# Gathering each expert's rows by index tables instead of through slot buffers in DRAM

## The chip, the cores and the metric

The kernel runs on one core of one Trainium2 chip. The metric is the device time of one execution in microseconds (us), taken as the median of several runs.

## The reference, cut to what matters

One decoder layer: four kinds of attention over 1024 tokens of width 1024, an output projection, a mixture of 64 experts with two experts per token, and a final norm. All arrays are float32. The expert part, which the change is about, computes:

```python
hf = h.reshape(t, d)                                   # 1024 x 1024
aff = sigmoid(hf @ router_w); sel = aff + router_b     # 1024 x 64
_, e_idx = top_k(where(in_best_group, sel, -1e30), 2)  # two experts per token
gate = take(aff, e_idx); gate = gate / sum(gate)
# order the 2048 (token, choice) rows by expert, in blocks of rows
out = (silu(xb @ w_gate[e]) * (xb @ w_up[e])) @ w_down[e]
y = zeros.at[row_tok].add(out * row_gate[:, None])     # sum of a token's two rows
x = x + g_m * y; return rms_norm(x, norm_final_g)
```

Each expert has three weight matrices of 1024 x 512, 1024 x 512 and 512 x 1024.

## The kernel before, in words

The program is a chain of blocks; each block has one instruction list per engine, and a new block begins when all engines have ended the one before. Semaphores written out by hand set the order within a block. First come the input projections, then the attention block (`attend`, from line 1609), the output projection (line 779), the router (line 933), the expert loop (line 1260), a block for experts with more than 128 rows (line 1447, which runs no expert on this input), and the final sum and norm (line 1530).

**Attention.** Six mixers run one after the other, each in jobs of eight score tiles. SP loads a job's queries and keys (`load_job`, line 1652), GpSimd (POOL) makes the bias tile (line 1750), PE computes scores (line 1777), transposes and values. At the head of every mixer but the first, POOL also writes zeros to the DRAM buffers: 33 transfers of 512 KB in all (lines 1723 and 1728), seven at most at one mixer's head.

**Router.** VectorE (DVE) normalises the eight row tiles into `xn`; PE transposes them (line 973) and multiplies by the router's weights (line 982). DVE picks two experts per token into the one-hot array `hot`, and PE counts, for every row, the rows ahead of it that go to the same expert (lines 988 to 990). From this DVE makes each row's slot in a list sorted by expert (`row_slot`, line 1090); POOL then scatters `xn` to the DRAM buffer `slots_in`, 16 indirect DMAs of 128 rows (line 957). DVE goes on with the tables for blocks past 128 rows (lines 1093 to 1121). SP has by then loaded weights for expert 0 and one matrix of expert 1.

**Expert loop.** An expert with more than 64 rows ("full") has a tile of 128 rows by 1024. One with up to 64 rows ("half") has its 64 rows cut at the middle, the two halves of 512 columns one above the other in 128 partitions. POOL loads the rows from `slots_in` (line 1347, two DMAs per expert, always 64 or 128 whole rows; what lies past the expert's last row belongs to its neighbour and its results are overwritten later). PE transposes (line 1162), DVE applies the shift and scale (lines 1208 and 1210), PE multiplies by gate and up (lines 1175 full, 1178 half), ScalarE (ACT) and DVE form the activation, PE multiplies by down (lines 1195, 1197), DVE writes `oe` (lines 1234, 1236), and ACT stores it to `slots_out` (line 1377). SP streams the weights, two sets of buffers: gate and up of expert n+2 are asked for when PE has ended gate and up of expert n (line 1266), down when down of n has ended (line 1272).

**End.** POOL gathers each token's two rows from `slots_out` (line 1545, 16 indirect DMAs through three pairs of buffers), DVE adds them to `x1` with their gates (line 1570), ACT squares, DVE scales (line 1562), SP stores.

Of the kernel before, what the change touches and what calls it, by code (L numbers as in the profile page):

```python
# [18 lines left out]
I32 = mybir.dt.int32  # L19
U32 = mybir.dt.uint32  # L20
# [45 lines left out]
IN_ROWS = 2 * T + EB  # L66
NOV_T = 16
NOV = (2 * T - 1) // (EB + 1)
OUT_ROWS = IN_ROWS + NOV * EB
# [36 lines left out]
def build(nc, x, c, ada_w, ada_b, norm_attn_g, norm_moe_g, norm_final_g, w_in, w_out,  # L106
# [10 lines left out]
    slots_in = dram("slots_in", [IN_ROWS, D])  # L117
    moe_rows = dram("moe_rows", [2, D])
    slots_out = dram("slots_out", [OUT_ROWS, D])

    with ctx:
# [8 lines left out]
        then = Chain(nc.gpsimd, sem("s_pool"))  # L130
        bank = ctx.enter_context(nc.psum_tensor("bank", [P, 8, 512], F32))
# [14 lines left out]
        row_slot = sb("row_slot", [P, NT, 2], I32)  # L146
        row_out = sb("row_out", [P, NT, 2], I32)
        starts = sb("starts", [1, NE], I32)
# [24 lines left out]
        zeros = squares  # L173
# [28 lines left out]
        s_zfill = sem("s_zfill")  # L202
# [364 lines left out]
        with nc.Block() as block:  # L567
# [179 lines left out]
        zeros = at_("zeros", [P, D])  # L747
# [4 lines left out]
            first_map=first_map, spare=spare, pool_spare=pool_spare, nil=nil, zeros=zeros, slots_in=slots_in, slots_out=slots_out, s_zfill=s_zfill, y=y, v_tok=v_tok, kc_t=kc_t, vc=vc, nsa_gate=nsa_gate, neg_lam=neg_lam,  # L752
# [123 lines left out]
        wu = [e_("wu0", [P, DC, DF])]  # L876
        wd = [e_("wd0", [P, FC, D])]
        gate_v = exp_w_gate[0].rearrange("e (p k) f -> e p k f", k=DC)
# [6 lines left out]
        h2_t = r_("h2_t", [P, DC, T])  # L885
        rw = r_("rw", [P, DC, NE])
        rb = r_("rb", [P, NE])
        aff = r_("aff", [P, NT, NE])
# [7 lines left out]
        hot = r_("hot", [P, 2, NT, NE])  # L896
        both = r_("both", [P, NT, NE])
        tiles_before = r_("tiles_before", [P, NT + 1, NE])
        before = r_("before", [P, NT, NE])
        tmp = r_("tmp", [P, NT, NE])  # L900
        iota_e = r_("iota_e", [P, NE])
        iota_g = r_("iota_g", [P, NE])
        steps = r_("steps", [P, 8])
        counts = r_("counts", [P, NE])
        cmp8 = r_("cmp8", [P, NE, 8])
        first = r_("first", [P, NE])
        ov_row = r_("ov_row", [P, NE])
        ovn = r_("ovn", [P, NE])
        ov_end = r_("ov_end", [P, NE])
        ov_base = r_("ov_base", [P, NE])  # L910
        ones_row = r_("ones_row", [P, NE])
        iota_b = r_("iota_b", [1, NOV_T])
        ended = r_("ended", [1, NOV_T, NE])

        begun = h2_t[0:1, 0, :].rearrange("p (b e) -> p b e", e=NE)
        over_f = r_("over_f", [1, 2 * NOV_T + 1])
        rank = r_("rank", [P, NT, 8])
        slot_f = r_("slot_f", [P, NT, 2])
        s_ld4 = sem("s_ld4")
        s_g6 = sem("s_g6")  # L920
# [1047 lines left out]
```

## Time and profile before

| | us |
|---|---|
| runs | 2334.33, 2342.02, 2364.62 |
| median | 2342.02 |
| profiled execution, its own time | 2348.56 |
| its span in the trace | 2346.9 |
| mean granted PE clock | 0.886 |

PE is busy for 81% of the span, DVE 36%, ACT 16%, POOL 10%. In the page's 40 slices the 16 DMA engines are 90% or more busy from the 21st to the 38th slice, which is the expert loop, and at most half busy in most slices ahead of it. A busy share is an average over stages with different limits, so each stage is read by itself. A row of a timeline gives the start, the length, the engine, the line, the operation with its tiles, and in brackets how long the engine had been idle and what ended the wait. "DMA share" is the mean busy share of the 16 DMA engines. "q1" is the queue that SP issues to, "q0" POOL's, "q10" ACT's.

### The profile page before, as it was taken

Reading aid. Unit: us, or ns where it says so; the run is one execution under the profiler, and the core shown is the slowest. Engines: PE = TensorE matmul, PEld = TensorE weight load, DVE = VectorE, ACT = ScalarE, POOL = GpSimd, SP = SyncE. Lnnn points to the kernel's source line nnn. Section 1 sums busy time; section 2 is a strip of 40 time slices with the busy share of each in tenths; the row PEclk is TensorE's granted clock in tenths of the full one; section 3 lists DMA queues with packets and bytes.
Section 4 is the critical chain, followed back from the end, with each engine's and each line's share of the span. In section 5 each row is a group of like instructions: output and inputs, shape, how many; then the busy total and the mean of one; then the engine's idle time right before and its main releaser. Section 6 shows DMA issues by size and latency. Waiting matters only on the chain. (4 is left out here: it accounts for less than half of the span.)

```text
span 2346.9 us, 37111 instructions
## 1 busy us (share of the span) xinstructions
PE 1893.2 (81%) x12207; PEld 1187.0 (51%) x12208; DVE 851.4 (36%) x2089; ACT 385.3 (16%) x961; POOL 225.6 (10%) x339
## 2 busy tenths in 40 slices
PE   4999999489999997986187777887888877988871
PEld 4455579367667785435044444444544544544530
DVE  2211210367535576124623223333233222333335
ACT  1100000067635574101000000000000000000002
POOL 0200000123101220000300000000000000000003
PEclk9999999589669698995589898999899988999995
DMA  6844200234723665003479999999999999999986
GB/s 223 306 159 157 81 36 1 47 85 138 196 57 108 153 146 172 0 12 146 184 281 396 393 398 384 392 400 393 399 399 395 407 398 391 397 377 383 392 353 220
DMA packets 137329, 583.98 MB, mean 249 GB/s; under 512 B 18652, under 2 KB 47444, under 8 KB 120852
## 3 DMA queue, kind: packets, MB, share of 16 engines
q1 hardware_dynamic: 103864, 483.61, 56.4%
q0 software_dynamic: 23136, 80.03, 10.0%
q10 hardware_dynamic: 10240, 19.14, 2.2%
q8 instruction: 56, 0.92, 0.2%
q14 instruction: 33, 0.27, 0.0%
HBM read 518.96 MB, written 63.77 MB: 248 GB/s over the span
## 5 line engine op out<-in xcount | busy, mean ns | idle before, releaser
L1178 PE MATMUL bank<-wg,xe_t 128*64 128x256 f32 x1760 | 255.3, 454 | 136.9 <-DMA wu<-in_exp_w_up 135.3
L1178 PEld LDWEIGHTS bank<-wg,xe_t 128*64 128x64 f32 x1760 | 166.8, 165 | 245.3 <-issue 208.6
L1197 PE MATMUL bank<-wd,act_t 128*64 128x512 f32 x880 | 203.5, 603 | 60.8 <-ACT act_t L1230 60.8
L1208 DVE TENSOR_TENSOR xe_mid<-bank,gain_half 128x512 f32<-128x512 f32 x55 | 38.0, 692 | 562.8 <-PE bank L1162 562.8
L352 PE MATMUL bank<-x,win 128*128 128x512 f32 x480 | 209.2, 593 | 1.9 <-ACT x L389 1.9
L1214 ACT ACTIVATE act_h<-bank 128x256 f32<-128x256 f32 (+1 forms) x64 | 26.5, 414 | 1063.0 <-PE bank L1178 781.1
L1178 PE MATMUL bank<-wu,xe_t 128*64 128x256 f32 x1760 | 200.3, 379 | 0.0
L1178 PEld LDWEIGHTS bank<-wu,xe_t 128*64 128x64 f32 x1760 | 142.6, 137 | 47.3
L1347 POOL DMA_DIRECT2D xe<-slots_in x128 | 67.0, 524 | 1009.2 <-PE bank L1162 995.5
L1834 ACT ACTIVATE probs<-probs,low 128x128 f32<-128x128 f32 (+3 forms) x224 | 148.6, 664 | 40.8 <-DVE low L1892 38.5
L1197 PEld LDWEIGHTS bank<-wd,act_t 128*64 128x64 f32 x880 | 70.1, 138 | 158.8 <-issue 158.8
L352 PEld LDWEIGHTS bank<-x,win 128*128 128x128 f32 x480 | 90.7, 191 | 109.1 <-issue 106.4
L1794 PE MATMUL bank<-ident,probs 128*128 128x128 f32 x788 | 142.2, 301 | 3.5 <-ACT probs_t L1848 3.5
L1814 PE MATMUL bank<-vb,probs_t 128*64 128x64 f32 x3024 | 139.5, 238 | 0.0
L1814 PEld LDWEIGHTS bank<-vb,probs_t 128*64 128x64 f32 x3024 | 111.5, 146 | 37.8 <-issue 36.6
L1777 PE MATMUL bank<-ka,qb 128*128 128x512 f32 (+3 forms) x272 | 115.0, 443 | 19.3 <-DMA neg_slope<-in_neg_slopes 11.0
L1222 DVE RECIPROCAL act_h<-act_h 128x256 f32<-128x256 f32 (+1 forms) x64 | 126.6, 1978 | 2.2
L1848 ACT COPY probs_t<-bank 128x128 f32<-128x128 f32 (+3 forms) x224 | 100.0, 446 | 145.0 <-PE bank L1794 143.9
L793 PE MATMUL bank<-wo,y_t 128*128 128x512 f32 x256 | 110.3, 593 | 1.7 <-DVE y_t L858 0.9
L1794 PEld LDWEIGHTS bank<-ident,probs 128*128 128x128 f32 x788 | 101.4, 156 | 19.9 <-issue 7.0
L369 PE MATMUL bank<-win,x 128*128 128x256 f32 (+4 forms) x640 | 98.7, 317 | 0.0
L1892 DVE CUSTOM_DVE_ANT_0 probs<-bank,bias 128x640 f32<-128x640 f32 (+8 forms) x160 | 98.3, 614 | 0.0
(298 smaller groups left out, 2045.1 us busy)
## 6 DMA issues: line engine op xcount, KB each, us to landing
wg<-in_exp_w_gate SPq DMA_DIRECT2D x64, 2048.0 KB, 18.7
wu<-in_exp_w_up SPq DMA_DIRECT2D x64, 2048.0 KB, 24.7
wd<-in_exp_w_down SPq DMA_DIRECT2D x64, 2048.0 KB, 25.3
ada<-in_ada_w SPq DMA_DIRECT2D x24, 1024.0 KB, 5.9
slots_out<-zeros POOLq DMA_DIRECT2D x32, 512.0 KB, 6.7
qk_rows<-xt POOLq DMA_DIRECT2D x28, 512.0 KB, 3.6
xe<-slots_in POOLq DMA_DIRECT2D x110, 128.0 KB, 6.8
slots_out<-oe ACTq DMA_DIRECT2D x110, 128.0 KB, 7.5
```

The costliest lines, as they stand in the source:

```text
L352: mm = pe.matmul(bank[:, 4 + i % 2, :], win[:, k, c0:c0 + P], ht[:, k, half * 512:half * 512 + 512], start=(k == 0), stop=(k == DC - 1))
L369: mm = pe.matmul(bank[:, 6 + b, at:at + w], ht[:, k, t * P:(t + 1) * P], win[:, k, c0:c0 + w], start=(k == 0), stop=(k == DC - 1))
L793: mm = pe.matmul(bank[:, 2 + 2 * (t % 2) + half, :], y_t[:, k, t * P:(t + 1) * P], wo[:, k, half * 512:half * 512 + 512], start=(k == 2), ...
L1178: mm = pe.matmul(gate_up[buf][h * HB:(h + 1) * HB, i, 0:DF // 2], rows_of_chunk(k, full), w[:, k, h * DF // 2:(h + 1) * DF // 2], **ends)
L1197: mm = pe.matmul(bank[half * HB:(half + 1) * HB, DOWN, :], flat[:, at:at + HB], w, **ends)
L1222: dve.reciprocal(h, h).then_inc(sems[1], 1)
L1777: mm = pe.matmul(o, qb[b][:, queries], ka[b][:, keys], start=True, stop=m.is_diff)
L1794: mm = pe.transpose(bank[:, 4 + j // 4, j % 4 * P:(j % 4 + 1) * P], probs[:, k % 4, j * P:(j + 1) * P], ident[:, :])
L1814: mm = pe.matmul(bank[q, 6 + i % 2, 0:HD], probs_t[:, i % 2, j, q], vb[b][:, first + j, :], start=(j == 0), stop=(j == nb - 1))
L1834: act.activation(p, p, ACT.Exp, bias=low[:, i:i + 1], scale=-1.0, accum_out=total[:, i:i + 1]).then_inc(s_exp, 1)
L1848: act.copy(probs_t[0:kw, i % 2, 0:min(nb, 4), :].rearrange("p a b -> p (a b)"), bank[0:kw, 4, 0:w]).then_inc(s_cp0, 1)
L1892: dve.tensor_tensor_reduce(out=probs[:, k % 4, 0:w], in0=s, in1=add, scale=-1.0, scalar=neg_sink[:, b:b + 1] if m.is_swa else HUGE, op0=AL ...
```

## The change

The DRAM buffers `slots_in` and `slots_out` go, and with them the zero fills and POOL's and ACT's plain DMAs per expert. `xn` is stored in token order to `xn_rows` by eight DMAs of 512 KB as its tiles are made. Each row has a code, its token (plus one) for reading and its token and choice (plus one) for writing. POOL multiplies the one-hot of experts by the codes, DVE makes a one-hot of the row's place within its expert, and 16 matmuls sum the products into a table of 128 places by 64 experts, twice (for reading and for writing); a 17th matmul gives the table for half tiles. A place without a row gets an index past the end, which the indirect DMA leaves out. In the expert loop POOL copies one column of the table and issues one indirect gather (`xe` from `xn_rows`) and one indirect scatter (`oe` to `expert_out`) per expert; `oe` has two buffers. A half tile's index takes rows of 512 columns. `expert_out` holds a token's two rows side by side, so the end reads it in eight plain DMAs, all at once into a buffer for all tiles.

```diff
-    slots_in = dram("slots_in", [IN_ROWS, D])
+    xn_rows = dram("xn_rows", [T, D])
-    slots_out = dram("slots_out", [OUT_ROWS, D])
+    expert_out = dram("expert_out", [2 * T, D])
...
-                    pool.dma_start(slots_in[2 * T:IN_ROWS, :], zeros[:, :]).then_inc(s_zfill, 16)
-                    for row in range(filled, min(filled + 7 * P, OUT_ROWS), P):
-                        pool.dma_start(slots_out[row:row + P, :], zeros[:, :]).then_inc(s_zfill, 16)
...
                 sp.dma_start(wg[1][:, :, :], gate_v[1]).then_inc(s_gu[1], 16)
+                sp.dma_start(wu[1][:, :, :], up_v[1]).then_inc(s_gu[1], 16)
...
                 for t in range(NT):
-                    for j in range(2):
-                        pool.indirect_dma_start(
-                            out=slots_in, out_offset=bass.IndirectOffsetOnAxis(ap=row_slot[:, t, j:j + 1].bitcast(U32), axis=0),
-                            in_=xn[:, t, :], in_offset=None).then_inc(s_scat, 16)
-                pool.wait_ge(s_scat, 16 * 2 * NT)
+                    pool.wait_ge(s_xn4, t + 1)
+                    pool.dma_start(xn_rows[t * P:(t + 1) * P, :], xn[:, t, :]).then_inc(s_xst, 16)
+                for j in range(2):
+                    pool.wait_ge(s_hot, j + 1)
+                    for c in range(2):
+                        pool.tensor_tensor(hot_codes[:, j * NT:(j + 1) * NT, c, :], hot[:, j, :, :],
+                                           codes[:, j, :, c].rearrange("p (t a) -> p t a", a=1).to_broadcast([P, NT, NE]),
+                                           ALU.mult).then_inc(s_codes, 1)
...
+                pe.wait_ge(s_codes, 4)
+                for n in range(2 * NT):
+                    if n % NT == 0:
+                        pe.wait_ge(s_slot_hot, n // NT + 1)
+                    mm = pe.matmul(bank[:, 5, 0:2 * NE], slot_hot[:, n, :], hot_codes[:, n, :, :].rearrange("p c e -> p (c e)"),
+                                   start=(n == 0), stop=(n == 2 * NT - 1))
...
+                for j in range(2):
+                    link(dve.tensor_tensor(tmp[:, :, :].rearrange("p t e -> p (t e)"), bank[:, 3, :],
+                                           hot[:, j, :, :].rearrange("p t e -> p (t e)"), ALU.mult))
+                    link(dve.reduce_sum(rank_f[:, j, :], tmp[:, :, :], AX_X))
+                    for t in range(NT):
+                        last = dve.tensor_scalar(slot_hot[:, j * NT + t, :], iota_r[:, :], rank_f[:, j, t:t + 1], None, ALU.is_equal)
+                    last.then_inc(s_slot_hot, 1)
...
+        def gather_rows(pool, index, buf, full, done):
+            rows = table_rows(xn_rows, full)
+            pool.indirect_dma_start(
+                out=xe[buf][:, 0:rows.shape[1]], out_offset=None, in_=rows,
+                in_offset=bass.IndirectOffsetOnAxis(ap=index[:, :].bitcast(U32), axis=0),
+                bounds_check=rows.shape[0] - 1, oob_is_err=False).then_inc(done, 16)
...
+                for n in range(3):
+                    gather(n, n % 2)
+                with pool.Fori(0, NE // 2 - 2) as it:
+                    gather(it * 2 + 3, 1)
+                    scatter(it * 2, 0)
+                    gather(it * 2 + 4, 0)
+                    scatter(it * 2 + 1, 1)
...
-                        act.wait_ge(s_out5, n * 32 + 32)
-                        act.wait_ge(s_oe_v, n + 2)
-                        for rows, tile in halves(slots_out, start, full, oe):
-                            act.dma_start(rows, tile).then_inc(s_out5, 16)
...
                 products(0, 0)
+                gates()
...
+                pairs = expert_out.rearrange("(t p j) d -> t p (j d)", p=P, j=2)
                 for t in range(NT):
+                    sp.dma_start(rows_ab[:, t, :, :].rearrange("p j d -> p (j d)"), pairs[t]).then_inc(s_xr[t], 16)
```

DVE between the router's counts and the first expert, before (the rows for blocks past 128 rows follow):

```order
L1075 COPY before<-bank 128x512
L1076 COPY counts<-bank 128x64
L1078 SCALAR_TENSOR_TENSOR first<-ones_row,counts 128x64
L1079 TENSOR_TENSOR first<-first,counts 128x64
L1080 CAST starts<-first 1x64
L1081 CAST sizes<-counts 1x64
L1088 TENSOR_TENSOR keep<-before,first 128x512
L1065 TENSOR_TENSOR tmp<-hot,keep 128x512
L1066 TENSOR_REDUCE slot_f<-tmp 128x8
L1065 TENSOR_TENSOR tmp<-hot,keep 128x512
L1066 TENSOR_REDUCE slot_f<-tmp 128x8
L1090 CAST row_slot<-slot_f 128x16
```

and after (`h_t` at line 1094 is the one-hot of places, which shares that array's memory; the rows from line 1101 wait for PE's tables, and two like the last follow):

```order
L1090 TENSOR_TENSOR tmp<-bank,hot 128x512
L1092 TENSOR_REDUCE rank_f<-tmp 128x8
L1094 TENSOR_SCALAR h_t<-iota_r,rank_f 128x128 x8
L1090 TENSOR_TENSOR tmp<-bank,hot 128x512
L1092 TENSOR_REDUCE rank_f<-tmp 128x8
L1094 TENSOR_SCALAR h_t<-iota_r,rank_f 128x128 x8
L1097 COPY counts<-bank 128x64
L1098 CAST sizes<-counts 1x64
L1101 COPY slot_codes<-bank 128x128
L1103 TENSOR_SCALAR pad_full<-slot_codes 128x128
L1104 SCALAR_TENSOR_TENSOR idx_full<-slot_codes,pad_full 128x128
L1107 TENSOR_SCALAR pad_half<-bank 128x128
```

The slots went, the one-hots and the tables came, and the gates and the tables for large experts moved behind the first expert's products (`gates()`).

POOL at the start of the expert loop after the change, for expert 0 (`ix_in` is one column of the table):

```order
L1346 MEMSET xe 128x1024 x2
L1260 TENSOR_LOAD sizes
L1260 ISA x2
L1261 COMPARE_AND_BRANCH
L1356 COPY ix_in<-idx_full 128x1
L1239 TENSOR_TENSOR pool_idle<-ones 128x1
L1246 DMA xe<-xn_rows,ix_in 128x1024
```

Before, two register loads and two plain DMAs stood in this place; now two memsets, a copy, a one-column operation and one indirect DMA.

## Rows read from the trace of the kernel before

**Rows 1.** Windows, expert loop: length, busy PE, PEld, DVE, ACT, POOL, clock, DMA share, GB/s
```profile
1200.00:2270.00 1070.00, 858.82 (x5054) 486.58 (x5054) 338.96 (x434) 50.07 (x123) 62.76 (x120) 0.93 1.01 394
```

**Rows 2.** DMA, 1200 to 2280 us: queues (packets, MB, share of 16 engines), then issues
```profile
q1 hardware_dynamic: 50901, 389.24, 91.2%
...
q0 software_dynamic: 6277, 17.83, 5.8%
...
q10 hardware_dynamic: 9920, 18.62, 4.5%
...
slots_out<-oe ACTq DMA_DIRECT2D x106, 128.0 KB, 7.6
...
slots_out<-oe ACTq DMA_DIRECT2D x18, 256.0 KB, 8.0
```

**Rows 3.** Waits, 1200 to 2270 us: waiter, releaser, us in total, times, longest us
```profile
POOL xe L1347 <- PE bank L1162: 972.9, 60, 27.2
...
PE bank L1178 <- DMA wu<-in_exp_w_up: 132.7, 35, 7.4
```

**Rows 4.** Timeline, router to second expert: start us, us, instruction [idle before, its releaser]
```profile
1127.79 0.69 DVE L1075 COPY before<-bank 128x512 f32<-128x512 f32 x1 [0.18 <-PE bank L990]
...
1133.69 1.47 POOL L957 DMA_INDIRECT slots_in<-xn,row_slot  x1 [80.47 <-DVEq L1091]
...
1161.03 0.17 DVE L1397 COPY gain_half<-moe_perm 128x8 f32<-128x8 f32 x1 [10.99 <-PEq L933]
...
1162.93 1.17 POOL L1347 DMA_DIRECT2D xe<-slots_in  x2 [7.81 <-issue]
...
1167.99 1.97 PE L1162 MATMUL bank<-ident,xe 128*128 128x128 f32 x8 [40.30 <-DMA xe<-slots_in]
...
1189.65 0.35 SPq L1266 DMA_DIRECT2D wg<-in_exp_w_gate  x1
```

**Rows 5.** Timeline rows that give prices of single operations
```profile
1068.27 12.99 PE L982 MATMUL bank<-rw,h_t 128*128 128x64 f32 x64 [0.95 <-issue]
...
1130.28 0.69 DVE L1065 TENSOR_TENSOR tmp<-hot,keep 128x512 f32<-128x512 f32 x1
...
1144.82 0.43 DVE L1117 TENSOR_SCALAR before<-before 128x512 f32<-128x512 f32 x1
...
577.72 1.03 POOL L1739 TENSOR_TENSOR vb<-v_tok,nil 128x512 f32<-128x512 f32 x1
...
571.84 0.96 POOL L1720 MEMSET zeros<- 128x1024 f32 x1
```

**Rows 6.** Attention stage: three timeline rows, then one window (columns of rows 1)
```profile
573.72 3.69 POOL L1728 DMA_DIRECT2D slots_out<-zeros  x7
...
588.38 0.47 PE L1777 MATMUL bank<-ka,qb 128*128 128x128 f32 x1 [3.38 <-DMA sink<-in_swa_sinks]
...
788.83 0.47 PE L1777 MATMUL bank<-ka,qb 128*128 128x128 f32 x1 [2.49 <-DMA neg_slope<-in_neg_slopes]
...
590.00:594.00 4.00, 4.00 (x36) 3.55 (x35) 1.46 (x6) 1.46 (x5) 0.00 (x0) 0.50 1.05 214
```

**Rows 7.** Timeline of the end; third row: waits for slots_out, us and times
```profile
2296.59 1.14 ACTq L1377 DMA_DIRECT2D slots_out<-oe  x2
...
2302.12 1.01 POOL L1545 DMA_INDIRECT row_a<-slots_out,row_out  x1 [70.79 <-PEq L1530]
...
2309.03 1.28 DVE L1570 SCALAR_TENSOR_TENSOR x<-row_a,row_gate,x 128x1024 f32<-128x1024 f32 x1 [12.67 <-DMA row_b<-slots_out,row_out]
...
  DVE x L1570: 15.6, 4
...
2342.61 1.28 DVE L1562 SCALAR_TENSOR_TENSOR x<-x,rs,g_fin 128x1024 f32<-128x1024 f32 x1
```

**Rows 8.** DMA issues of the whole run: count, KB each, median us to landing
```profile
slots_in<-xn,row_slot POOLq DMA_INDIRECT x16, 4.4
...
ada<-in_ada_w SPq DMA_DIRECT2D x24, 1024.0 KB, 5.9
```

More of the change, by code:

```diff
@@ L875, in build @@
         wg = [e_(f"wg{i}", [P, DC, DF]) for i in range(2)]
-        wu = [e_("wu0", [P, DC, DF])]
+        wu = [e_(f"wu{i}", [P, DC, DF]) for i in range(2)]
         wd = [e_("wd0", [P, FC, D])]
+        aff = e_("aff", [P, NT, NE])
+        hot = e_("hot", [P, 2, NT, NE])
+        tmp = e_("tmp", [P, NT, NE])
+        counts = e_("counts", [P, NE])
+        steps = e_("steps", [P, 8])
+        ones_row = e_("ones_row", [P, NE])
+        iota_b = e_("iota_b", [P, NOV_T])
+        iota_r = e_("iota_r", [P, EB])
+        codes = e_("codes", [P, 2, NT, 2])
+        rank_f = e_("rank_f", [P, 2, NT])
+        ov_base = e_("ov_base", [P, NE])
+        idx_full = e_("idx_full", [P, 2, NE], I32)
+        idx_half = e_("idx_half", [P, 2, NE], I32)
         gate_v = exp_w_gate[0].rearrange("e (p k) f -> e p k f", k=DC)
@@ L1072, in _ @@
-                for j in range(2):
-                    link(dve.tensor_tensor(row_gate[:, :, j], rank[:, :, j], rank[:, :, 2], ALU.mult))
-                dve.wait_ge(s_pre, 1)
-                link(dve.tensor_copy(before[:, :, :].rearrange("p t e -> p (t e)"), bank[:, 3, :]))
-                link(dve.tensor_copy(counts[:, :], bank[:, 4, 0:NE]))
-                link(dve.tensor_tensor_scan(first[:, :], ones_row[:, :], counts[:, :], 0.0, ALU.mult, ALU.add))
-                link(dve.tensor_tensor(first[:, :], first[:, :], counts[:, :], ALU.subtract))
@@ L1080, in _ @@
-                dve.tensor_copy(starts[:, :], first[0:1, :]).then_inc(s_starts, 1)
-                dve.tensor_copy(sizes[:, :], counts[0:1, :]).then_inc(s_starts, 1)
-                wide_e = lambda ap: wide(ap, [P, NT, NE], "p (a e) -> p a e", a=1)
-                def slots(o, table):
-                    for j in range(2):
-                        pick(o[:, :, j], table, j)
-                link(dve.tensor_tensor(keep[:, :, :], before[:, :, :], wide_e(first[:, :]), ALU.add))
-                slots(slot_f, keep[:, :, :])
@@ L1151, in build @@
         s_oe_v = sem("s_oe_v")
-        s_out5 = sem("s_out5")
+        s_out5 = [sem(f"s_out5{i}") for i in range(2)]
+        s_clean = sem("s_clean")
+        s_ix_in = sem("s_ix_in")
+        s_ix_out = sem("s_ix_out")
         gate_up = [bank[:, 2 * i:2 * i + 2, :] for i in range(2)]
@@ L1338, in _, with gather @@
             def _(pool):
-                def load_rows(n, b):
-                    start = row_start(pool, n)
+                for i in range(2):
+                    pool.memset(xe[i][:, :], 0.0).then_inc(s_clean, 1)
+                pool.wait_ge(s_clean, 2)
+                def gather(n, b):
                     def stage(full):
@@ new lines, in _ @@
+                    there(dve.reduce_sum(block_no, ov_steps[:, :, :], AX_X))
+                    there(dve.scalar_tensor_tensor(out=inside, in0=block_no, scalar=-float(EB), in1=both_ranks, op0=ALU.mult, op1=ALU.add))
+                    for j in range(2):
+                        there(dve.tensor_tensor(tmp[:, :, :], hot[:, j, :, :], wide(ov_base[:, :], [P, NT, NE], "p (a e) -> p a e", a=1), ALU.mult))
+                        there(dve.reduce_sum(ov_no[:, 2, j, :], tmp[:, :, :], AX_X))
+                    there(dve.tensor_tensor(base_no, base_no, block_no, ALU.add))
@@ L1573, in _ @@
                             link(last)
[L1574 removed]
+                    last.then_inc(s_x1_done, 1)
                     if t >= 1:
@@ L1645, in attend @@
     s_spare = sem("s_spare")
-    s_spare_p = sem("s_spare_p")
+    s_idle = have["s_idle"]
     s_inv = sem("s_inv")
```

366 lines of the change are left out of this document (210 added, 156 removed).

## The prediction

> **What bounds the kernel now.** I read the windows first, to cut the run into stages, then the DMA queues and the waits of the longest stage, then the timeline at its two edges, and last the attention stage, where the change also takes something away.
>
> The expert loop is the longest stage. In a window of 1070 us inside it the 16 DMA engines are busy all the time (share 1.01) and move 394 GB/s, while PE is busy for 858.82 us [rows 1]. SP's queue, which brings the weights, takes 91.2% of that time, and the other two, rows in (q0, 17.83 MB, 5.8%) and rows out (q10, 18.62 MB, 4.5%), take the rest [rows 2]. PE's longest wait there is for the up weights, 132.7 us in all, and POOL stands idle for 972.9 us waiting for PE [rows 3]. So the loop goes at the rate of the DMA engines; what shortens it is bytes or packets less, and a faster engine gives nothing.
>
> Ahead of the loop is a stretch in which everything waits for one chain: DVE has the counts at 1127.79, the scatter's first DMA leaves at 1133.69, the block ends before 1161.03, POOL asks for the first rows at 1162.93, PE transposes them at 1167.99, and SP asks for the next weights only at 1189.65, when PE is through with expert 0 [rows 4]. From there the loop is bound by DMA, so whatever the chain loses or gains ahead of 1189.65 moves the rest one for one. At the end, POOL's gathers and then DVE's adds are the chain [rows 7].
>
> **Head of the loop.** Removed are the slot arithmetic, 16 scatters, and the second trip of the rows. The new chain starts at the same 1127.7, since PE's counting is unchanged. DVE: two times a product and a sum of 128x512 at 0.69 each [rows 5], and eight one-hots of 128x128. No such operation is in the trace; 128x512 of this kind takes 0.43 [rows 5], so each costs between a quarter of it, 0.11, and all of it; I take 0.2, as a small operation keeps a fixed part. That is 2 x (1.38 + 1.6) = 6.0 us, to 1133.7. PE: the last eight of the 16 table matmuls come after that. PE's eight transposes of 128 columns at 1167.99 took 1.97, 0.246 each, at the low clock that PE has here too [rows 4]; a matmul is two such passes (the router's 64 products of a half came as passes of 0.203 for 64 columns [rows 5]). So eight cost 8 x 2 x 0.246 = 3.9 us, and the first eight run under DVE's second half: to 1137.6. By columns alone from the router's row it would be 6.5. Then six operations of 128x128 on DVE and one matmul, about 2 us: 1139.6. POOL's four products of 128x512, at 1.03 [rows 5], run from the moment `hot` is ready, some 8 us ahead of that, and cost nothing; were DVE faster, they would be next. The stores of `xn` leave as soon as its tiles are made; their cover is the 80.47 us in which POOL idled ahead of the scatter [rows 4]. The boundary between blocks: I keep 1.5 us (the last scatter's landing to 1161.03), so 1141.
>
> POOL then clears two tiles (0.96 each [rows 5]), reads the size and copies the column. Before, from 1161.03 to the first issue were 1.9 us with two register loads; I take 1.9 for the memsets and 2.0 for the rest, to 1144.9. An indirect DMA of 128 rows of 4 KB lands 4.4 us after its issue [rows 8]. PE starts at 1149.3, against 1167.99: **19 us less**. Both ends: with the dearest one-hots and matmuls 13, with the cheapest 22. Gate and up of expert 1 have landed either way. The gates moved behind the first products (about 9 us of DVE: four operations of 0.69, two more, two of 1.2, small ones) delay the transposed rows of expert 2; PE has gate, up and down of experts 1 and 0 to do meanwhile, which is as long, and after that weights are the wait. Without that cover it would be 9 us once.
>
> **Expert loop.** Removed: POOL's and ACT's plain DMAs of whole tiles, 53 half and 9 full ones in the window's stores [rows 2]. Added: one gather and one scatter per expert that move only rows that exist. Those are 16 x 128 = 2048 [rows 8], of 4096 bytes: 8.39 MB in and 8.39 MB out, against 17.83 and 18.62. In time, the two queues took (5.8% + 4.5%) of 1080 us = 111 us; the same price per MB for 8.39 MB each (62.6 / 17.83 = 3.5 and 48.6 / 18.62 = 2.6 us per MB) is 51. So at most 60 us are saved. At least 0, if a left-out row costs what a moved one does, or if the rows that remain lie on the same DMA engines: each weight matrix is cut over 16 engines and lands when the last engine is done, and the valid rows of a tile are always its first ones. A tile of a full expert fills at least half of the partitions. No row shows how an indirect DMA deals rows to engines, none lies nearer to one end, and I take the middle, **28 us**. PE does not stop it: its DMA waits in this loop are 132.7 us [rows 3].
>
> The Trainium skill, "DMA: Bandwidth & Descriptors", section "The descriptor swizzle", gives a deal: engine 0 writes partitions 0 to 3 and 32 to 35, and so on, and engine 8 begins at partition 64. By it the busiest engine keeps four of eight rows of a half tile that holds at most 32 rows, and all of a full one, so an estimate by that page is 40 us saved at most and a total 12 us lower. No run here shows the deal.
>
> POOL gets two indirect issues per expert, 0.96 to 1.47 each [rows 4], two copies and four one-column operations, about 4 us in a step of 1080 / 62 = 17.4 us [rows 2]. In its list scatter n stands ahead of gather n+4, so that gather waits for `oe` of n; it is needed two steps later, and plain stores of half tiles landed in 7.6 us [rows 2]. ACT loses its store and its wait for it: nothing, since ACT is not late. `oe` has two buffers: nothing.
>
> **Attention.** The zero fills go. At the second mixer's head seven of 512 KB leave at 573.72, and PE then waits 3.38 us for its operands; at another 2.49 [rows 6]. Seven fills are 3.7 MB, 9 us of all DMA engines at 394 GB/s, so both waits should go. After the first, PE ran at half its clock (0.50 at 590 to 594 [rows 6]), which costs some 3 us more. Sum **9 us**; ends 2 (the operands' own loads are as long) and 12. The clock may fall at another place than before; it moves the stage by as much either way.
>
> **End.** The last store: ACT's at 2296.59 becomes a copy and a scatter by POOL, about 1 us later; but ACT no longer issues stores between its copies, 1 us earlier. The first gathered pair was there at 2309.03, 6.9 us after POOL's first issue [rows 7]. A plain load of 1024 KB lands in 5.9 [rows 8], the first of a row sooner, so I count 2.5 us. DVE's stalls for later pairs were 15.6 less the first wait of 12.67, 3 us [rows 7]; the eight loads are issued at once and 8.4 MB take 21 us against DVE's 31, so they go. **6 us**; ends 3 and 8.
>
> **Sum.** 19 + 28 + 9 + 6 = 62 us. The profiled execution took 2348.56, so 2286.5. It lies 6.5 above the median of the runs, so I forecast a median of 2280. All low ends together give 18 us, all high ends 102.
>
> **Rivals.** *All bytes saved count.* The remaining rows spread over all engines, or the limit is one of bytes in all. For it: packets of all queues add up to a share of 1.01. Against it: nothing shows the spread. Then 56 in place of 28: 2252. The Trainium skill, in "DMA: Bandwidth & Descriptors", section "Where 436 GB/s comes from", states a limit of HBM for one core of about 358 GB/s, by which bytes alone would count. The trace moved 394 [rows 1], above that limit, so by the measurement it does not bind here.
>
> *Nothing saved in the loop.* Left-out rows cost as much as others. For it: half of a DMA's price may be its descriptors. Against it: packets here cost by their bytes. Then 34 us: 2308.
>
> *POOL becomes the bound: slower.* An indirect DMA with a bounds check may take POOL far longer than the 0.96 to 1.47 us without [rows 4]. It decides when two of them and 2 us of small work pass the step of 17.4 us, that is above 7.7 us each. At 9 us the step is 20, 62 steps make 1240 us where they took 1080 [rows 2], so 160 - 34 = 126 us slower: 2468. For it: nothing in the trace has a check. Against it: it would need six times the price seen.
>
> **Chances.** Forecast 0.46, all bytes 0.20, nothing in the loop 0.27, POOL 0.07. About 2% (47 us, below 2295) is what a measurement of this kernel can tell from no change. The forecast passes it three times in four, all bytes always, nothing in the loop hardly: 0.35 + 0.20 + 0.04 = 0.59 faster, 0.06 slower, 0.35 within. The range takes the sum's ends, 2342 - 102 = 2240 and 2342 - 18 = 2324, and leaves out POOL's case and the far ends.
>
> **What would show it.** Right: PE's first transposes 19 us earlier against the counts; q0 at about 16.8 MB in the loop and q10 empty; the DMA share still near 1 and PE's waits for up weights about as long per expert; no PE wait at the second mixer's head; the first add 4 to 5 us after the last block. Wrong: POOL's indirect DMAs of several us each, packets in number as before, or a DMA share below 0.9, by which PE or POOL would be the bound.

## The result, and the profile after

| | before | after |
|---|---|---|
| runs, us | 2334.33 to 2364.62 (4 runs) | 2208.71 to 2225.92 (4 runs) |
| median, us | 2339.72 | 2217.27 |
| span of the profiled execution, us | 2346.9 | 2216.8 |

The changed kernel is faster: the ratio is 0.9457, with a 95% interval of 0.938 to 0.9534. That is 122 us, twice the 62 us forecast, and 23 us below the low end of the range. Between the two profiled executions the difference is 130.1 us. The stages can be cut at instructions that both traces have:

| stage | before | after | difference | prediction |
|---|---|---|---|---|
| start to output projection | 933.8 | 921.6 | -12.2 | -9 |
| to the counts on DVE | 194.0 | 197.0 | +3.0 | 0 |
| counts to PE's first transposes | 40.2 | 19.5 | -20.7 | -19 |
| to the loop's first weight request | 21.6 | 20.2 | -1.4 | 0 |
| first to last request for gate weights | 1059.3 | 969.3 | -90.0 | -28 |
| to the last `oe` | 46.8 | 41.3 | -5.5 | 0 |
| to the end of the span | 51.2 | 47.8 | -3.4 | -6 |

Ratios and stages are of executions within 1.5% of a kernel's fastest; e3's profile is of a slower one, so its stages are not read.

So the surprise is one stage. SP's requests for gate weights, one for each of 62 experts, give the loop's length; first the row of the kernel before, then of the changed one (nanoseconds of one request, least, median and most, then the start of the first and the last in us):

```profile
L1266 SPq DMA_DIRECT2D wg<-in_exp_w_gate x62: 332/333/347, 1189.6 to 2248.9; - x62
```

```profile
L1274 SPq DMA_DIRECT2D wg<-in_exp_w_gate x62: 332/333/347, 1158.4 to 2127.7; - x62
```

The same queues as in [rows 2], now of the changed kernel from 1160 to 2130 us (packets, MB, share of the 16 engines):

```profile
q1 hardware_dynamic: 49194, 380.92, 95.1%
q0 software_dynamic: 10768, 16.11, 4.5%
```

q10 is gone, and q0 moves 16.11 MB in and out where two queues moved 36.45 (the windows are 970 and 1080 us long, and each holds the loop). That was expected. What was not is the price. From share, length and MB of such a row comes the time of all engines per MB. The weights (q1) cost 0.912 x 1080 / 389.24 = 2.53 us per MB before [rows 2] and 0.951 x 970 / 380.92 = 2.42 now. The loop's 61 intervals move some 384 MB of weights, so 0.11 us per MB is 42 us, in bytes that the change does not touch. The rows that POOL moves cost 2.71 us per MB; POOL's loads of before cost 3.5, while ACT's stores cost 2.6 [rows 2].

The window that answers to [rows 1] (columns as there) shows the rate up from 394 to 409 GB/s while the engines' share fell from 1.01 to 0.99:

```profile
1200.00:2100.00 900.00, 774.57 (x4616) 444.65 (x4614) 309.84 (x393) 45.74 (x112) 174.34 (x448) 0.96 0.99 409
```

PE's wait for up weights fell with it, to 86.1 us from 1200 to 2120 us, where the kernel before has 121.6 in the same window (132.7 in the longer one of [rows 3]; waiter, releaser, us in total, times, longest):

```profile
PE bank L1177 <- DMA wu<-in_exp_w_up: 86.1, 33, 4.4
```

The head of the loop, as a timeline of the changed kernel (start, length, instruction, idle time before it and its releaser):

```profile
1118.65 0.69 DVE L1090 TENSOR_TENSOR tmp<-bank,hot 128x512 f32<-128x512 f32 x1 [4.20 <-PE bank L1004]
...
1127.35 0.29 DVE L1101 COPY slot_codes<-bank 128x128 f32<-128x128 f32 x1 [2.10 <-PE bank L1011]
...
1129.82 1.87 POOL L1346 MEMSET xe<- 128x1024 f32 x2 [16.75 <-POOLq L933]
...
1133.77 1.15 POOL L1246 DMA_INDIRECT xe<-xn_rows,ix_in  x1 [0.62 <-issue]
...
1138.17 1.97 PE L1161 MATMUL bank<-ident,xe 128*128 128x128 f32 x8 [9.94 <-DMA xe<-xn_rows,ix_in]
```

From counts to transposes it took 19.5 us, where [rows 4] had 40.2. An indirect DMA takes POOL 1.0 to 1.2 us per issue, and POOL is busy for 174 of the 900 us above, so it does not become the bound.

### The profile page after: what moved, and what is told of

Read it like the earlier page. It is cut to its first block and busy times, and to the rows that moved or that the text cites. A ratio compares the mean times of both kernels' runs of the same rounds, so it can differ in the third digit from the quotient of the medians.

```text
span 2216.8 us, 37012 instructions
## 1 busy us (share of the span) xinstructions
PE 1871.3 (84%) x12241; PEld 1184.2 (53%) x12242; DVE 847.3 (38%) x2088; ACT 384.9 (17%) x961; POOL 319.6 (14%) x678
## 5 line engine op out<-in xcount | busy, mean ns | idle before, releaser
L1177 PE MATMUL bank<-wg,xe_t 128*64 128x256 f32 x1760 | 236.3, 428 | 93.7 <-DMA wu<-in_exp_w_up 90.6
L1177 PEld LDWEIGHTS bank<-wg,xe_t 128*64 128x64 f32 x1760 | 159.9, 155 | 190.2 <-issue 143.4
L1239 POOL TENSOR_TENSOR pool_idle<-ones 128x1 f32<-128x1 f32 x254 | 48.3, 190 | 769.8 <-DVE oe L1235 638.0
L346 PEld LDWEIGHTS bank<-x,win 128*128 128x128 f32 x480 | 90.9, 191 | 109.0 <-issue 106.2
```

Of the source, the lines that this page charges most:

```text
L346: mm = pe.matmul(bank[:, 4 + i % 2, :], win[:, k, c0:c0 + P], ht[:, k, half * 512:half * 512 + 512], start=(k == 0), stop=(k == DC - 1))
L1177: mm = pe.matmul(gate_up[buf][h * HB:(h + 1) * HB, i, 0:DF // 2], rows_of_chunk(k, full), w[:, k, h * DF // 2:(h + 1) * DF // 2], **ends)
```

## The experiments

Each run is told by its ratio to the kernel before, with the 95% interval, and by its loop, from the first to the last request for gate weights, read from one profile.

| run | ratio (interval) | loop, us |
|---|---|---|
| before | 1 | 1059.3 |
| changed, first / e11 | 0.9457 (0.938 to 0.9534) / 0.9487 (0.9454 to 0.952) | 969.3 / 969.2 |
| e1 before, spread rows | 1.0008 (0.9973 to 1.0043) | 1058.3 |
| e2 changed, plain loads | 0.9862 (0.979 to 0.9934) | 1064.4 |
| e3 changed, plain, spread | 0.9834 (0.9774 to 0.9894) | not read |
| e4 changed, no row left out | 0.9539 (0.9485 to 0.9592) | 992.6 |
| e5 changed, places spread | 0.9425 (0.9385 to 0.9464) | 957.2 |
| e6 before, loads by ACT | 1.0283 (1.023 to 1.0335) | 1130.1 |
| e7 before, one row per load | 0.9555 (0.9502 to 0.9609) | 953.1 |
| e8 changed, POOL late | 0.9417 (0.9375 to 0.946) | 966.4 |
| e9 before, one wide load | 0.9748 (0.9708 to 0.9788) | 995.8 |
| e10, e14 changed, fills back | 0.9496 (0.9453 to 0.9539), 0.9509 (0.9472 to 0.9547) | 969.4, 969.3 |
| e12 changed, both edits | 0.939 (0.9357 to 0.9423) | 956.0 |
| e13 before, late fills | 0.9933 (0.9901 to 0.9966) | 1054.7 |
| e15 before, two wide loads | 0.9719 (0.9661 to 0.9776) | 994.2 |

The loop's length tells more than the whole time: it is 969.2 to 969.4 us in the four profiles of the changed kernel, e10, e11 and e14, and in e8 and e13, which leave the loop alone too, 3 and 5 us off. Differences under 5 us are not read.

### Where do the rows come from? e1, e2, e3

The first guess was that loads of neighbouring rows crowd one part of DRAM, and gathers of scattered rows do not.

e1:

```diff
-                        for rows, tile in halves(slots_in, start, full, xe[b]):
-                            pool.dma_start(tile, rows).then_inc(s_xe[b], 16)
+                        for h in range(2):
+                            if full:
+                                rows = slots_in[ds(n + h * (HB * 16), HB, 16), :]
+                            else:
+                                rows = slots_in[ds(n, HB, 33), h * 512:h * 512 + 512]
+                            pool.dma_start(xe[b][h * HB:(h + 1) * HB, 0:rows.shape[1]], rows).then_inc(s_xe[b], 16)
```

> The kernel before; only the addresses that POOL's row loads in the expert loop read are changed: 64 rows 33 rows apart (16 apart for a full expert) in place of 64 neighbouring rows, from the same DRAM buffer, in the same pieces (so the experts compute on other rows). Theory A (the load of neighbouring rows is itself slow and slows the weights that move meanwhile): the row loads fall from 3.5 us of all engines per MB to about 2.6 (16 us less), the weights from 2.53 to 2.42 us per MB (42 us less), so about 58 us less: 2280. Theory B (the form of POOL's plain load is the slow thing, whatever it reads) and theory C (nothing interferes, only rows left out count): no change, 2340.

No change: 1.0008. The DMA queues from 1200 to 2120 us:

```profile
q1 hardware_dynamic: 42873, 330.60, 91.1%
q0 software_dynamic: 5676, 16.18, 6.2%
```

Weights 0.911 x 920 / 330.60 = 2.54 us per MB, rows 3.53: as before. Theory A falls.

e2 and e3, in the changed kernel (e3 with `ds(n + h * (HB * 7), HB, 7)` and `ds(n, HB, 15)` for the two kinds of rows; abridged: PE's waits count two loads per tile):

```diff
-                        gather_rows(pool, ix_in[b], b, full, s_xe[b])
+                        for h in range(2):
+                            if full:
+                                rows = xn_rows[ds(n * 14 + h * HB, HB), :]
+                            else:
+                                rows = xn_rows[ds(n * 14, HB), h * 512:h * 512 + 512]
+                            pool.dma_start(xe[b][h * HB:(h + 1) * HB, 0:rows.shape[1]], rows).then_inc(s_xe[b], 16)
```

> The changed kernel with its gathers replaced by the plain loads of whole tiles of before, 64 or 128 neighbouring rows of xn_rows (so the experts compute on other rows); the scatter stays. Moves about 9.5 MB more. Theory A and B: 25 us for these bytes at 2.6 us per MB, and on top the 16 us and 42 us of the slow loads and slowed weights come back: about 2217 + 83 = 2300. Theory C: 2217 + 25 = 2242.

> As the run before it, but the plain loads read 64 rows that lie 15 rows apart (7 apart for a full expert). Theory A: the bytes alone, 2242, with the weights at 2.42 us per MB. Theory B: as with neighbouring rows, 2300. Theory C: 2242.

2319.17 and 2313.55 us. The weights' queue of e2, then of e3, from 1200 to 2120 us:

```profile
q1 hardware_dynamic: 42582, 329.15, 93.6%
```

```profile
q1 hardware_dynamic: 42473, 327.33, 93.5%
```

2.62 and 2.63 us per MB: with plain loads the weights are slow in the changed kernel too, wherever the rows lie. Theory C falls with A, since the 9.5 MB more would have made 2242. What is slow is the plain load as it was written.

### What does leaving rows out save? e4 and e5

e4 (abridged: the same for the half table, and `pad_rows`, made by two iotas, holds a row for every place):

```diff
-                link(dve.tensor_scalar(pad_full[:, :], slot_codes[:, :], 0.5, 4.0 * T, ALU.is_lt, ALU.mult))
+                link(dve.scalar_tensor_tensor(out=pad_full[:, :], in0=slot_codes[:, :], scalar=0.5, in1=pad_rows[:, :], op0=ALU.is_lt, op1=ALU.mult))
```

> The changed kernel, but every place of a tile without a row of its own gathers some row of xn_rows (8 rows apart from partition to partition) and scatters into rows of a spare part of the output buffer that nothing reads, so that no row is left out and some 20 MB more move. If a left-out row costs nothing: 20 MB at 2.7 us per MB, 55 us more, 2272. If leaving rows out saves only half of their bytes, as the prediction took it: 28 more, 2245. If it saves nothing: 2217.

2236.86 us, and a loop of 992.6: moving every place costs 23.3 us. So by the loop, leaving rows out saves nearly what the half price of the prediction gave, 28, and far from the full 55. And with whole tiles moved in and out the loop is still 66.7 us shorter than before: most of the gain has nothing to do with fewer rows. Its queues, 1200 to 2120 us:

```profile
q1 hardware_dynamic: 45693, 352.32, 92.2%
...
q0 software_dynamic: 9984, 33.56, 9.0%
```

Weights 2.41, rows 2.47 us per MB: nothing is slow here.

e5:

```diff
-                pool.iota(iota_r[:, :], pattern=[[1, EB]], base=0, ...)
+                pool.iota(iota_r[:, :].rearrange("p (a b c) -> p a b c", a=2, b=16), pattern=[[64, 2], [1, 16], [16, 4]], base=0, ...)
```

> The changed kernel with another order of the places in a tile: the rank r of a row within its expert goes to partition 4 x (r mod 16) + r / 16 of its half, in place of partition r, so that the valid rows of a tile lie spread over its partitions; one pattern of an iota. If DMA engines are dealt partitions and the busiest one sets when a tile and the weights behind it land, the work that the left-out rows save, some 45 us by the packets, then counts in full where 20 us of it count now: up to 25 us less, 2195. If the spread does not matter: 2217, within 0.3%.

The loop falls by 12.1 us to 957.2 (e12, with the same edit, 956.0), and the time to 2204.47 us. The partitions do matter. That some DMA engines carry more when the valid rows lie in the first partitions is the likely reason, but it is argued: no row names the engine of a packet. Spread, leaving rows out saves 992.6 - 957.2 = 35.4 us (36.6 by e12) in place of 23.3. The window of e12 shows the engines full again and the rate up (columns of [rows 1]):

```profile
1200.00:2100.00 900.00, 780.41 (x4691) 448.89 (x4692) 312.51 (x399) 46.56 (x114) 178.04 (x456) 0.96 1.01 415
```

### What is slow in the plain load? e6, e7, e9, e15

e6 moves `load_rows` from POOL's list to ACT's (abridged: the list of POOL goes, and the last three experts are written out):

```diff
+                load_rows(0, 0)
+                load_rows(1, 1)
                 exponentials(0, 0)
+                load_rows(2, 0)
...
                         exponentials(n, b)
+                        load_rows(n + 2, b)
                         rest(n - 1)
```

> The kernel before with its row loads unchanged in form, rows and bytes, but issued by ACT on its hardware queue in place of POOL's software queue, each right after the exponentials of the expert two before. Theory B1 (what is slow is a plain load from POOL's software queue): rows fall from 3.5 to about 2.6 us per MB and the weights from 2.53 to 2.42, some 58 us less, 2283. Theory B2 (a plain load of rows into 64 partitions beside the weights is slow from any queue): no change, 2340.

Slower, 1.0283. The queues, 1200 to 2120 us:

```profile
q1 hardware_dynamic: 41413, 317.87, 89.7%
q10 hardware_dynamic: 16040, 29.45, 9.1%
```

Weights at 2.60 us per MB are as slow as in e2, so POOL's software queue is not the cause and B1 falls. The total says less: PE waited 179.3 us for ACT's copies where it waited 48.9 before (both from 1200 to 2120 us), since ACT now also issues the loads, and that was in no theory.

e7:

```diff
+                            if not isinstance(n, int):
+                                rows, tile = rows[0:1, :], tile[0:1, :]
                             pool.dma_start(tile, rows).then_inc(s_xe[b], 16)
```

> The kernel before with the row loads of the expert loop cut to one row of each 64 (so the experts compute on stale rows); the same number of loads, all stores, all weights. It prices the row loads as a whole. If they slow the weights as the packets read: 62 us of their own and 42 us of the weights' go, about 2240. If the weights' longer packets have another cause: 62 us go, 2280.

2240.31 us, and the loop is 106.2 us shorter. The weights' queue, 1200 to 2120 us:

```profile
q1 hardware_dynamic: 47692, 366.77, 95.8%
```

2.40 us per MB: without the loads' rows the weights are fast. The packets of the loads took 62 us before [rows 2] and take 3 here, so some 60 of the 106 us were the loads' own and the other 45 or so came through the weights.

e9, where a tile comes in one DMA over 128 partitions (abridged: the waits count one load per tile):

```diff
-                        for rows, tile in halves(slots_in, start, full, xe[b]):
-                            pool.dma_start(tile, rows).then_inc(s_xe[b], 16)
+                        if full:
+                            pool.dma_start(xe[b][:, :], slots_in[ds(start, EB), :]).then_inc(s_xe[b], 16)
+                        else:
+                            pool.dma_start(xe[b][:, 0:512], slots_in[ds(start, EB), 0:512]).then_inc(s_xe[b], 16)
```

> The kernel before with the row loads of a tile as one DMA over all 128 partitions in place of two over 64 each: a full tile as before, a half tile as 512 columns of 128 neighbouring rows (so the half experts compute on other data), the same bytes in pieces of 2 KB, from POOL's software queue. Theory B3 (a load into 64 partitions is slow and slows the weights, whatever queue, rows or form; one over 128 partitions is not): rows from 3.5 to about 2.6 us per MB and weights from 2.53 to 2.42, 58 us less, 2283. Theory B4 (any plain load of rows beside the weights does it, and only the indirect form does not): no change, 2340.

2277.96 us, 60 less than the kernel before measured beside it, and a loop of 995.8, 63.5 us shorter, with the same bytes from the same buffer on the same queue. Its queues, 1200 to 2120 us:

```profile
q1 hardware_dynamic: 45543, 351.71, 91.9%
q10 hardware_dynamic: 8839, 16.68, 4.7%
q0 software_dynamic: 4917, 16.52, 4.6%
```

Weights 2.40 and rows 2.56 us per MB, where [rows 2] gave 2.53 and 3.5. Only the loads were changed: ACT's stores, still from 64 partitions each, cost 0.047 x 920 / 16.68 = 2.6 as ever.

e15 separates the number of DMAs from their width: two loads per tile, each over 128 partitions (abridged: the half tile's loads; a full tile's take 512 columns each).

```diff
+                            for c in range(2):
+                                pool.dma_start(xe[b][:, c * 256:c * 256 + 256], slots_in[ds(start, EB), c * 256:c * 256 + 256]).then_inc(s_xe[b], 16)
```

> The kernel before with two row loads per tile, as before, but each over all 128 partitions and half of the columns (the half experts compute on other data), the same bytes in pieces of 1 and 2 KB. The one-load kernel changed two things at once, the number of DMAs and the partitions of each. If the partitions are the cause: rows and weights as in the one-load kernel, about 2280 (the pieces of 1 KB may cost the rows a few us). If the second DMA per tile is the cause: no change, 2340.

2277.86 us, a loop of 994.2, and the queues from 1200 to 2120 us at 2.41 and 2.62 us per MB:

```profile
q1 hardware_dynamic: 45409, 350.86, 91.9%
...
q0 software_dynamic: 5792, 16.52, 4.7%
```

So it is the 64 partitions. A load into half of the partitions is slow itself, 3.5 for 2.6 us per MB, and slows the weights that arrive meanwhile; a load over all 128 does neither. The changed kernel's gather covers 128 partitions, and by e9 that is worth 63 of the loop's 90 us (67 by e4). The Trainium skill, "SBUF — State Buffer", section "Door 1: The DMA port swizzle (why `[64,N]` ≈ `[32,N]`)", says that partitions 0 to 63 cover 8 of the 16 ports of the SBUF that DMA goes through, and partitions 0 to 127 all 16. The loads of e9 and e15 agree with it (2.56 and 2.62 us per MB against 3.5); ACT's stores from 64 partitions, at 2.6, show no such cost. That ports are the mechanism no run here shows; a gather cut into two of 64 partitions wasn't tried.

### POOL's products beside DVE: e8, e11, e12

```diff
+                pool.wait_ge(s_both, 1)
                 for j in range(2):
                     pool.wait_ge(s_hot, j + 1)
```

> The changed kernel with POOL's four products of 128x512 for the tables held until DVE has made its running counts. Theory: POOL's products slow DVE's own operations beside them (the sum of the two one-hots took 1.12 us where the kernel before has 0.69, the eight running counts 4.26 where it has 2.04), so the counts come 3 us earlier, while POOL ends its products about when PE wants them; at most 3 us less, 2214. Rival: POOL is then late, PE waits for it and the 3 us are lost again, 2217.

Two pairs of timeline rows, first of the changed kernel, where POOL's four products began at 1108.40:

```profile
1109.04 1.12 DVE L1083 TENSOR_TENSOR both<-hot 128x512 f32<-128x512 f32 x1
1110.20 4.26 DVE L1085 TENSOR_TENSOR tiles_before<-tiles_before,both 128x64 f32<-128x64 f32 x8
```

then of e8, where they wait:

```profile
1101.48 0.69 DVE L1084 TENSOR_TENSOR both<-hot 128x512 f32<-128x512 f32 x1
1102.20 2.04 DVE L1086 TENSOR_TENSOR tiles_before<-tiles_before,both 128x64 f32<-128x64 f32 x8
```

The same operations take 2.65 us less. Little of it reaches the end of the chain: PE's table products end 0.8 us later against the counts, and from the start of the output projection to expert 0's transposes e8 takes 215.7 us, the changed kernel 216.6 and e11 216.1. The ratio doesn't show it either: e8's interval overlaps with e11's. The Trainium skill, "GPSIMD Engine Reference", section "1. Specifications", names the SBUF interface that GpSimd shares with the vector engine, with contention when the latter reads two inputs from SBUF. These operations do, and the rows agree (0.69 to 1.12 us).

> The changed kernel once more, as the ground for its variants: 2217, a ratio of 0.945 to the kernel before.

> The changed kernel with both small edits at once: the places of a tile spread over its partitions, and POOL's table products held until DVE has its running counts. If the two are independent, their gains add: some 12 us for the spread and 3 to 10 for the products, 2197 to 2202 where the changed kernel of the same call has 2217.

Measured side by side, e11 (no edit) gave 2221.16 us and e12, with the edits of e5 and e8, 2199.3. The intervals (0.9454 to 0.952 and 0.9357 to 0.9423) lie apart, so e12 beats both kernels, by 1.0% the changed one. Of the 22 us, 13 are the loop's, so the spread's. From the start of the output projection to expert 0's transposes e12 takes 215.8 us where e11 took 216.1, so nothing can be told of the late products, and most of the rest lies in attention, whose length moves by more than that, as the next section shows.

### The zero fills: e10, e13, e14

e10 and e14 put the fills back (abridged: the same loop, `fill_out` for `slots_out`):

```diff
+                    for row in range(filled, min(filled + 7 * P, out_rows), P):
+                        pool.dma_start(fill_out[row:row + P, :], zeros[:, :]).then_inc(s_zfill, 16)
+                        filled += P
```

> The changed kernel with the 33 zero fills of the attention stage put back, as the same transfers at the same places, into buffers that nothing reads. Theory (the fills were what cost in attention): the operands of two mixers wait again and the output projection starts at 934 in place of 922, 12 us more than the changed kernel of the same call. Rival (the 12 us are where the granted clock happened to fall): no more than 3 us.

> The changed kernel with the zero fills put back, as before, in more rounds: 12 us more than the changed kernel (a ratio to the kernel before of 0.954) if the fills were the cost, 0.949 if the granted clock decides.

e13, in the output projection's block of the kernel before, with the lines in attention taken out (abridged):

```diff
+                pool.wait_ge(s_xr[NT - 1], 16)
+                pool.dma_start(slots_in[2 * T:IN_ROWS, :], zeros_o[:, :]).then_inc(s_zfill, 16)
+                for row in range(0, OUT_ROWS, P):
+                    pool.dma_start(slots_out[row:row + P, :], zeros_o[:, :]).then_inc(s_zfill, 16)
```

> The kernel before with its 33 zero fills moved out of the attention stage into the output projection, behind the loads there, where the DMA queues are empty (0 GB/s from 1000 to 1050 us); nothing else is changed. If the fills cost what the prediction took (9 us) or what the two profiles differ by where the projection starts (12 us, 933.8 against 921.6): 9 to 12 us less than the kernel before, 2327. If the granted clock decides the stage and the fills only the waits in it: within 5 us of the kernel before.

e10 and e14 gave 2217.28 and 2223.12 us, 0.9496 and 0.9509: not told from the changed kernel's 0.9457 and 0.9487. e13 gave 0.9933, with an interval of 0.9901 to 0.9966, so 8 to 23 us less than before. PE's waits for operands in the attention stage (460 to 935 us) show the fills in both directions, but the clock moves the stage as much. The kernel before:

```profile
PE bank L1777 <- DMA neg_slope<-in_neg_slopes: 11.0, 2, 8.6
...
PE bank L1777 <- DMA sink<-in_swa_sinks: 5.9, 2, 3.4
```

the changed one:

```profile
PE bank L1858 <- DMA neg_slope<-in_neg_slopes: 8.5, 1, 8.5
...
PE bank L1858 <- DMA sink<-in_swa_sinks: 2.6, 1, 2.6
```

and e10:

```profile
PE bank L1872 <- DMA neg_slope<-in_neg_slopes: 10.2, 2, 8.5
PE bank L1872 <- DMA cq<-cum_rows: 6.9, 1, 6.9
...
PE bank L1872 <- DMA sink<-in_swa_sinks: 6.3, 2, 3.5
```

e10 waits 12 us longer than the changed kernel, and yet its output projection starts at 925.0, against 921.6 and, in e11, 924.3. From 460 to 920 us its PE is busy for 414.10 us at a granted clock of 0.86, the changed kernel's for 423.13 at 0.85; these 9 us less take back most of the 12. First e10, then the changed kernel (columns of [rows 1]):

```profile
460.00:920.00 460.00, 414.10 (x4469) 313.60 (x4470) 287.44 (x1176) 262.43 (x710) 83.01 (x115) 0.86 0.48 131
```

```profile
460.00:920.00 460.00, 423.13 (x4484) 320.60 (x4484) 292.42 (x1182) 264.86 (x713) 64.50 (x81) 0.85 0.40 96
```

In e5, whose attention is the changed kernel's, the projection starts as early as 898.7, at a clock of 0.91 in the same window. So where the low one of PE's two levels (1.2 and 2.4 GHz) falls can move this stage by more than the fills do. Over all profiles the fills show all the same. The projection starts at 925.0 to 937.3 us in the eight with fills in attention (before, e1, e6, e7, e9, e10, e14, e15; median 933.5) and at 898.7 to 924.3 in eight without (changed, e2, e4, e5, e8, e11, e12, e13; median 919.7). So by the medians they cost some 14 us there (8 in the changed kernel and its variants alone: e10 and e14 against a median of 920.2 without).

That the whole times of e10 and e14 don't show it comes from the next stage. From the start of the projection to expert 0's transposes they took 211.0 and 210.5 us, the changed kernel and e11 216.6 and 216.1. In e10 the router's second 64 products ran faster, at a granted clock of 0.73 from 1075 to 1105 us, than in e11, at 0.61 from 1074 to 1104; first e10, then e11:

```profile
1079.32 7.33 PE L1000 MATMUL bank<-rw,h_t 128*128 128x64 f32 x64 [0.95 <-ACT h_t L1026]
```

```profile
1078.72 12.29 PE L996 MATMUL bank<-rw,h_t 128*128 128x64 f32 x64 [0.95 <-ACT h_t L1022]
```

How the 14 us split between waits and clock stays open.

## Why the prediction was wrong, step by step

**The step that failed is the bound of the expert loop.** The prediction took POOL's 3.5 us per MB as the price of a row, let the rows that remain pay it as well, left the weights' time as it was, and concluded that "at most 60 us are saved", of which it took 28. The loop lost 90.0. 63.5 us of it come from the wide load alone (e9: 1059.3 to 995.8) and 23.3 from the rows left out (e4 against the changed kernel); the 3 us left are below what is read. The sign of it stood in [rows 2]: POOL's rows cost 3.5 us per MB and ACT's 2.6, though both move half and full tiles of the same bytes. Both numbers were worked out, and nothing was asked of their difference. (The middle of its own 0 and 60 is 30; 28 is half of the 56 that it names for all bytes. Nothing hangs on that.)

**The left-out rows** were sized about right, 23.3 us for 28, and the reason given for taking less than all, that the valid rows lie on few engines, fits: spreading them gave 12 to 13 us more (e5, e12). The rule of the Trainium skill that the prediction weighed ("DMA: Bandwidth & Descriptors", section "The descriptor swizzle"), by which the partitions of a transfer are dealt to engines, agrees in kind; no row here names the engines.

**The head** came to 20.7 us from the counts on (and 1.4 after), 19 forecast. The parts fit: DVE's one-hots end 6.1 us after the counts (6.0), the tables 8.7 (9.9; PE's granted clock was 0.69 there, where the prediction took the 0.50 of the transposes), POOL's first gather lands in 4.4 (4.4). Wrong in it is "cost nothing" for POOL's products: they lengthen DVE's operations ahead of the counts by 2.65 us, near the 3.0 by which that stage grew. With the products held (e8) the stage is 1.5 us shorter, 195.5, though little of that reaches the transposes. The gates, called covered, cost 1.1 us once: PE idles that long for the third expert's rows.

**Attention**, 9 forecast, 12.2 in the two profiles, 8 to 23 in e13, 14 by the medians over all profiles and 8 in the changed kernel's alone: the term is of the right size. PE's stall at 588.38 [rows 6] is gone. The split between waits and clock did not come out of these runs.

**The end** gave 3.4 for 6. The stalls for later pairs went, as the prediction said, but the first pair came 0.5 us earlier in place of 2.5: the loads leave only at 2176.69, 5.8 us after the last scatter was issued. The last two scatters landed 2.3 us after their issue (median), so most of the rest lies in the change from one block to the next. The changed kernel's end:

```profile
2168.99 0.69 DVE L1235 TENSOR_TENSOR oe<-bank,gate_half 128x512 f32<-128x512 f32 x1 [5.06 <-PE bank L1196]
...
2170.87 1.01 POOL L1253 DMA_INDIRECT expert_out<-oe,ix_out  x1 [0.51 <-issue]
...
2176.69 5.01 SPq L1637 DMA_DIRECT2D rows_ab<-expert_out  x8
2181.80 5.29 DVE L1664 SCALAR_TENSOR_TENSOR x<-rows_ab,row_gate,x 128x1024 f32<-128x1024 f32 x4 [12.12 <-DMA rows_ab<-expert_out]
```

**The loop's tail** was not in the sum and gave 5.5 us. "ACT loses its store and its wait for it: nothing, since ACT is not late" fails on the last experts, where no weights are waited for. In the kernel before, ACT's last copy waits for a store and starts 7.83 us after the copy ahead of it, where the changed kernel has 5.50; that is 2.3 us. Another 2.6 are PE's clock: the last product took 6.23 us at a granted clock of 0.58, after PE had idled 2.89 us for that copy, and 3.65 at 1.00 in the changed kernel. The last product ran at 0.57 to 0.68 in six of the seven profiles of the kernel before and its variants, and at 1.00 in e13, where PE had idled as long, and in nine of the changed kernel and its variants; why is not shown. The kernel before, then the changed one:

```profile
2288.89 0.37 ACT L1230 COPY act_t<-bank 128x256 f32<-128x256 f32 x1 [7.46 <-DMA slots_out<-oe]
2289.41 6.23 PE L1197 MATMUL bank<-wd,act_t 128*64 128x512 f32 x16 [2.89 <-ACT act_t L1230]
```

```profile
2164.53 0.37 ACT L1229 COPY act_t<-bank 128x256 f32<-128x256 f32 x1 [5.12 <-PE bank L1183]
2165.30 3.65 PE L1196 MATMUL bank<-wd,act_t 128*64 128x512 f32 x16 [0.81 <-ACT act_t L1229]
```

**The rivals.** POOL as the bound did not come: its indirect DMAs take 1.0 to 1.2 us. "All bytes saved count" (2252) was nearer to the time than the forecast but for another reason; its own mechanism shows in part when the places are spread, so its nearness is luck. None of the cases held the one that decided.

## What to carry to other kernels

Work out the time per MB of every queue in a DMA-bound stage, and where two queues pay differently for the same bytes, find out why before anything else: here loads cut into two of 64 partitions cost 60 us, and one edit in the old kernel (e9, whose half experts read other rows) prices it. A DMA into the SBUF beside a stream of weights should cover all 128 partitions, and rows that may be left out should lie spread over them. Work moved to an idle POOL is not free while DVE is on the critical path with operations of two inputs, though here it cost no more than 3 us.

## What the runs showed of the hardware that was not expected

- Loads into 64 partitions slow the weights that arrive beside them: 2.53 to 2.63 us per MB (kernel before, e1, e2, e3, e6), 2.40 to 2.42 without (changed kernel, e4, e7, e9, e15), from POOL's queue as from ACT's. Stores from 64 partitions do not: 2.6 us per MB in [rows 2] and in e9.
- A place that an indirect DMA leaves out saves its bytes only in part: 23.3 us of the loop with the valid rows together, 35 to 37 with them spread, where 20 MB at 2.7 us per MB would make some 55.
- Products on POOL lengthened DVE's operations of two inputs beside them by 60 to 110%: 0.69 to 1.12 and 2.04 to 4.26 us.
